# Interleaved opening, moved weight splits, crosswise level scores and thirteen unused fp32 products in a hybrid encoder on 8 cores

**Profiler page.** One profiled execution on the slowest core, in us unless ns is written; L12 is line 12 of the kernel. 1 busy time (PEld: TensorE's weight loads), 2 busy tenths in 40 slices (PEclk: granted clock), 3 DMA queues, 4 the chain that ended last, 5 costly groups with the idle time before them and its releaser, 6 DMA issues.

```text
span 607.9 us, 9519 instructions; the slowest of 8 cores (595.5 to 607.9 us)
## 1 busy us (share of the span) xinstructions
PE 558.3 (92%) x3780; PEld 490.2 (81%) x3780; DVE 403.8 (66%) x614; ACT 320.6 (53%) x414; POOL 12.4 (2%) x11
## 2 busy tenths in 40 slices
PE   3869798999999979999999999899989969999995
PEld 1248797888877778899999999688988859999884
DVE  4067766477666655487677954655779348888894
ACT  5543343333325363664734336667896167878871
POOL 0000000000000000002021100000000000000000
PEclk9979898999999989999999999899999997999998
DMA  8966885302120713307233049998589997999900
GB/s 251 331 186 187 263 275 210 138 10 71 35 70 10 256 47 139 139 1 222 88 116 139 9 140 291 344 325 314 170 323 293 342 333 273 327 341 333 360 22 35
DMA packets 21940, 117.90 MB, mean 194 GB/s; under 512 B 2168, under 2 KB 6664, under 8 KB 9096
## 3 DMA queue, kind: packets, MB, share of 16 engines
q1 hardware_dynamic: 21896, 117.30, 57.3%
HBM read 116.76 MB, written 0.53 MB: 193 GB/s over the span
## 4 chain that ended last, share of the span: by engine, by line
PE 71%; DVE 9%; DMA 9%; ACT 6%; issue 4%; SPq 1%; DVEq 0%; ACTq 0%
PE BANK L587 47%; DMA RAW<-in_stream 5%; PE PG L688 5%; DMA XT<-in_xt 3%; DVE RAW L1264 3%; PE PM L699 3%; DVE LO L537 2%; ACT HI L920 2%; PE PG L712 2%; PE BANK L610 2%; PE PG L733 2%; PE PG L760 2%; PE PG L734 2%; PE BANK L644 1%; PE PV L769 1%
## 5 line engine op out<-in xcount | busy, mean ns | idle before, releaser
L537 DVE TENSOR_TENSOR LO<-RAW,HI 128x2048 fp32r<-128x2048 f32 (+1 forms) x73 | 164.3, 2262 | 31.4 <-ACT HI L920 24.4
L587 PE MATMUL BANK<-HI,HS 128*128 128x256 f32 x880 | 165.2, 289 | 7.8 <-ACTq L996 4.3
L920 ACT ACTIVATE HI<-RAW 128x2048 fp32r<-128x2048 f32 (+1 forms) x73 | 137.9, 1895 | 32.0 <-DMA RAW<-in_stream 22.6
L587 PEld LDWEIGHTS BANK<-HI,HS 128*128 128x128 f32 x880 | 139.4, 195 | 10.4 <-ACTq L996 4.7
L587 PE MATMUL BANK<-LO,HS 128*128 128x256 f32 x440 | 125.6, 285 | 0.0
L587 PE MATMUL BANK<-HS,HI 128*128 128x512 f32 (+1 forms) x384 | 111.7, 369 | 2.4 <-DVE LO L537 2.4
L587 PEld LDWEIGHTS BANK<-LO,HS 128*128 128x128 f32 x440 | 85.7, 195 | 0.0
L587 PEld LDWEIGHTS BANK<-HS,HI 128*128 128x128 f32 x384 | 70.3, 190 | 13.0 <-DVE LO L537 2.6
L587 PE MATMUL BANK<-HS,LO 128*128 128x512 f32 (+1 forms) x192 | 70.1, 365 | 0.0
L587 PE MATMUL BANK<-HI,H2H 128*128 128x256 f32 x168 | 49.6, 295 | 4.6 <-DVE LO L537 4.6
L1264 DVE CUSTOM_DVE_ANT_0 RAW<-RAW,CB 128x1024 f32<-128x1024 f32 x36 | 44.1, 1225 | 12.6 <-DMA RAW<-in_stream 11.5
(11 more groups left out here) (269 smaller groups left out, 828.3 us busy)
## 6 DMA issues: line engine op xcount, KB each, us to landing
RAW<-in_stream SPq DMA_DIRECT2D x100, 1024.0 KB, 8.0
XT<-in_xt SPq DMA_DIRECT2D x4, 1024.0 KB, 15.8
BIAS<-in_bias SPq DMA_DIRECT2D x8, 320.0 KB, 9.6
RAW<-in_stream SPq DMA_DIRECT2D x2, 512.0 KB, 5.4
G<-gate_rows SPq DMA_DIRECT2D x2, 512.0 KB, 11.4
CSTG<-in_cst SPq DMA_DIRECT2D x1, 640.0 KB, 9.6
CB<-in_c SPq DMA_DIRECT2D x1, 512.0 KB, 3.8
XO<-in_xo SPq DMA_DIRECT2D x1, 512.0 KB, 10.6
```

The source lines that it names most:

```text
L537: ins = engine.tensor_tensor(part(LO, k, *c), part(RAW, k, *c), high_cols(p, *c).bitcast(F32), ALU.subtract)
L587: last = pe.matmul(to, l, r, start=(k == 0 and m == 0), stop=(k == n - 1 and m == 2))
L920: F(high_cols(p, 0, width), part(RAW, k, 0, width), ACT.Copy).then_inc(hi_done, 1)
```

**Starting point.**

| what | value |
|---|---|
| time, median of 3 runs | 609.95 us (609.2 to 612.56) |
| the profiled execution | 609.68 us; span of its slowest core 607.9 us |
| spans of the cores | 595.5 to 607.9 us, granted clock 0.974 to 0.98 |
| TensorE busy | 558.3 us (92%) |
| VectorE, ScalarE, GpSimd busy | 403.8 (66%), 320.6 (53%), 12.4 us (2%) |
| chain that ended last | PE 71%, DVE 9%, DMA 9%, ACT 6% |
| DMA | 117.90 MB, mean 194 GB/s |
| 290 to 360 us (levels) | TensorE busy 70.0 of 70 us; VectorE 9.5 of 10 us in 330 to 340 |
| 470 to 500 us (output, second norm) | TensorE busy 25.3 of 30 us; DMA share 1.00, 336 GB/s |
| 500 to 570 us (FFN) | TensorE busy 66.7 of 70 us; DMA share 0.94, 323 GB/s |

**Reference program.**

```python
c_act = jax.nn.silu(c)
mod = c_act @ w_ada[l] + b_ada[l]
shift1, scale1, gate1, shift2, scale2, gate2 = jnp.split(mod[:, None, :], N_MOD, axis=-1)
h = rmsnorm(x, norm1_w[l]) * (1.0 + scale1) + shift1
p = h @ w_in[l]
...
merged = (g_na * (o_na @ w_proj_na[l]) + g_gla * (o_gla @ w_proj_gla[l]) + g_hg * (o_hg @ w_proj_hgrn[l]))
x = x + gate1 * (merged @ w_out[l])
h = rmsnorm(x, norm2_w[l]) * (1.0 + scale2) + shift2
ff = (jax.nn.silu(h @ w_ffn_gate[l]) * (h @ w_ffn_up[l])) @ w_ffn_down[l]
x = x + gate2 * ff
return rmsnorm(x, final_norm_w)
```

**Patch.** Modulation of chunks 0 and 1 moves from TensorE to VectorE and that of 2 and 5 to TensorE, in pairs (2,3), (4,5), (6,7); XT is loaded ahead of the stream; piece 0 comes third in it, and VectorE makes its high part. Thirteen fp32 products whose result nobody reads run beside the norm. Later "ada" pieces are reordered. The splits of the second to fourth FFN pieces get other places. Each level's scores become one product of full width per head in place of two of half width, with each operand's halves computed from the opposite direction.

```diff
-ADA_PE = (0, 1, 3, 4, 6, 7)
-ADA_PAIR = {0: 0, 3: 1, 6: 2}
-STREAM = [("w", 0)] + [("ada", e) for e in range(NADA1)] + [("w", 1)] + [("ada", e) for e in range(8, 11)]
+ADA_PE = (2, 3, 4, 5, 6, 7)
+ADA_PAIR = {2: 0, 4: 1, 6: 2}
+STREAM = [("ada", 0), ("ada", 1), ("w", 0)] + [("ada", e) for e in range(2, NADA1)] + [("w", 1)] + [("ada", e) for e in range(8, 11)]
...
         if _e[1] in P_UP[1:4]:
-            _ahead = _e[1] - P_PR[3 + _e[1] - P_UP[0]] if _e[1] < P_UP[3] else _e[1] - P_OUT[0]
-        SPLIT_AT.append(max(_e[1] - _ahead, _from))
+            _ahead = _e[1] - (P_PR[-1] if _e[1] == P_UP[1] else P_OUT[0])
+        SPLIT_AT.append(0 if _e[1] in RAW_ONLY else max(_e[1] - _ahead, _from))
...
-LOW_AT = [min(a + 1, n) for n, a in enumerate(SPLIT_AT)]
+LOW_AT = [P_OUT[0] if n in P_UP[1:3] else min(a + 1, n) for n, a in enumerate(SPLIT_AT)]
...
     if p in P_OUT:
-        return 0
+        return P_UP[2] - P_OUT[0] if p == P_OUT[0] else 0
...
-                if s == 1:
+                if s == 0:
                     for k in range(4):
                         sp.dma_start(XT[:, 2 * k:2 * k + 2, :], xt[:, 2 * k:2 * k + 2, :]).then_inc(x_bias_ld[k], 16)
...
+        def level_half(l, d, half):
+            s = LEVELS[l]
+            return blocks(XB[(2 * l + (d != half)) % 4][:, :, :], s)[:, :, :, half * s:(half + 1) * s]
+
         def level_diff(engine, l, d):
             v, r = px_view(d, LEVELS[l])
-            own(engine, engine.tensor_tensor(blocks(XB[(2 * l + d) % 4][:, :, :], LEVELS[l]), v, r, ALU.subtract), diff_ready[d])
+            for half in range(2):
+                c = slice(half * LEVELS[l], (half + 1) * LEVELS[l])
+                own(engine, engine.tensor_tensor(level_half(l, d, half), v[:, :, :, c], r[:, :, :, c], ALU.subtract), diff_ready[d])
...
             def level_scores(l):
-                s = LEVELS[l]
                 def pairs(h, tile, rows):
-                    xf, xb = XB[2 * l % 4][rows, tile, :], XB[2 * l % 4 + 1][rows, tile, :]
-                    cut = lambda ap: ap.rearrange("p (b t) -> p b t", t=2 * s)
-                    to = cut(PG[:, head_cols(h)])
-                    pe.matmul(to[:, :, s:], xf, cut(xf)[:, :, s:], start=True, stop=True)
-                    return pe.matmul(to[:, :, 0:s], xb, cut(xb)[:, :, 0:s], start=True, stop=True)
+                    return pe.matmul(PG[:, head_cols(h)], XB[2 * l % 4][rows, tile, :], XB[2 * l % 4 + 1][rows, tile, :],
+                                     start=True, stop=True)
                 return pairs
...
+            def idle_products(n):
+                for _ in range(n):
+                    pe.matmul(PG[:, 0:256], ONES, ZERO[:, 0:256], start=True, stop=True)
...
+            idle_products(8)
+            pe.wait_ge(rstd1, 1)
+            idle_products(5)
             pe.wait_ge(c_ready, 1)
-            modulation_sums(0)
-            pe.wait_ge(rstd1, 1)
-            modulation_columns(0)
             weights(0)
             for k in range(KD):
+                first_products(k, False)
                 if k + 2 in ADA_PAIR:
                     modulation_sums(k + 2)
-                first_products(k, False)
+                first_products(k, True)
                 if k + 2 in ADA_PAIR:
                     modulation_columns(k + 2)
-                first_products(k, True)
...
-            high_part(0)
...
+            ada_rows(0)
+            ada_rows(1)
+            dve.wait_ge(raw_ld[slot_of(0)], 16 * NTH_LOAD[("w", 0)])
+            dve.tensor_copy(high_cols(0, 0, COLS), RAW[slot_of(0)][:, :]).then_inc(hi_done, 1)
             low_part(dve, 0)
+            modulation(0)
             dve.wait_ge(rstd1, 3)
...
-            scaled_chunk(0)
-            for k in range(KD):
-                if k + 1 < KD:
-                    scaled_chunk(k + 1)
-                dve.wait_ge(h_hi, k + 1)
-                own(dve, stt(HS[:, KD + k, :], XT[:, k, :], MOD[:, k:k + 1], HS[:, k, :].bitcast(F32), ALU.add, ALU.subtract), h_lo)
-                if k == 6:
+            for k in range(0, KD, 2):
+                scaled_chunk(k)
+                scaled_chunk(k + 1)
+                for j in (k, k + 1):
+                    dve.wait_ge(h_hi, j + 1)
+                    own(dve, stt(HS[:, KD + j, :], XT[:, j, :], MOD[:, j:j + 1], HS[:, j, :].bitcast(F32), ALU.add, ALU.subtract), h_lo)
+                if k == 4:
                     low_part(dve, 1)
```

More of the change, by code:

```diff
@@ L100 @@
 NADA1, NADA = 8, 24
-ADA_PE = (0, 1, 3, 4, 6, 7)
-ADA_PAIR = {0: 0, 3: 1, 6: 2}
-STREAM = [("w", 0)] + [("ada", e) for e in range(NADA1)] + [("w", 1)] + [("ada", e) for e in range(8, 11)]
-STREAM += [("w", 2)] + [("ada", e) for e in range(11, 15)] + [("w", n) for n in (3, 4, 5, 6)] + [("ada", 15), ("w", 7), ("w", 8)]
-STREAM += [("ada", 16), ("ada", 17), ("w", 9), ("ada", 18), ("w", 10), ("ada", 19)] + [("w", n) for n in range(11, 16)]
+ADA_PE = (2, 3, 4, 5, 6, 7)
+ADA_PAIR = {2: 0, 4: 1, 6: 2}
+STREAM = [("ada", 0), ("ada", 1), ("w", 0)] + [("ada", e) for e in range(2, NADA1)] + [("w", 1)] + [("ada", e) for e in range(8, 11)]
+STREAM += [("w", 2)] + [("ada", e) for e in range(11, 14)] + [("w", n) for n in (3, 4, 5, 6)] + [("ada", 14), ("w", 7), ("w", 8), ("w", 9)]
+STREAM += [("ada", 15), ("ada", 16), ("w", 10), ("ada", 17), ("ada", 18), ("ada", 19)] + [("w", n) for n in range(11, 16)]
 STREAM += [("ada", 20), ("w", 16), ("ada", 21), ("w", 17), ("ada", 22), ("w", 18), ("w", 19), ("ada", 23)]
 STREAM += [("w", n) for n in range(20, NP)]
-ADA_OUT = {8: 1.1, 9: 1.2, 10: 1.3, 11: 1.4, 12: 1.5, 13: 1.6, 14: 1.7, 15: 6.9, 16: 7.2, 17: 7.3, 18: 8.9, 19: 9.9,
+ADA_OUT = {8: 1.1, 9: 1.2, 10: 1.3, 11: 1.4, 12: 1.5, 13: 1.6, 14: 6.9, 15: 7.5, 16: 8.8, 17: 8.9, 18: 9.4, 19: 9.7,
            20: 15.1, 21: 16.1, 22: 16.8, 23: 17.5}
@@ L139 @@
         if _e[1] in P_UP[1:4]:
-            _ahead = _e[1] - P_PR[3 + _e[1] - P_UP[0]] if _e[1] < P_UP[3] else _e[1] - P_OUT[0]
-        SPLIT_AT.append(max(_e[1] - _ahead, _from))
+            _ahead = _e[1] - (P_PR[-1] if _e[1] == P_UP[1] else P_OUT[0])
+        SPLIT_AT.append(0 if _e[1] in RAW_ONLY else max(_e[1] - _ahead, _from))
         _free.append((_e[1] + 1, _k))
     elif _e[1] < NADA1:
-        _free.append((_e[1] / NADA1, _k))
+        _free.append((_e[1] / NADA1 - (_e[1] < 2), _k))
     else:
@@ L564, in _ @@
                                 pool.wait_ge(qd_in, 1)
-                            if l > 1:
-                                pool.wait_ge(pg_done, PG_AT[f"lv{l - 2}"])
+                            if l:
+                                pool.wait_ge(pg_done, PG_AT["base"] if l == 1 else PG_AT[f"lv{l - 2}"])
                             level_diff(pool, l, 0)
@@ L789, in modulation_columns @@
                     pe.wait_ge(mod_read, ADA_PAIR[n])
+                else:
+                    pe.wait_ge(rstd1, 1)
                 for j in range(4):
@@ L956, in modulation_rows @@
                 F(ROWS_IN[:, :], PG[:, 0:HALF], ACT.Copy).then_inc(sum_read, 1)
-            modulation_rows(0)
             for k in range(KD):
@@ L961, in _ @@
                 F(HS[:, k, :], XT[:, k, :], ACT.Identity, bias=MOD[:, k:k + 1]).then_inc(h_hi, 1)
-                if k + 2 in ADA_PAIR:
-                    modulation_rows(k + 2)
+                if k + 1 in ADA_PAIR:
+                    modulation_rows(k + 1)
                 if k == 5:
@@ L1096, in level_exp @@
             def level_exp(l):
[L1097 to L1102, removed]
+                for d in range(2):
+                    act.wait_ge(diff_ready[d], 2 * l + 2)
+                    step(F(level_half(l, d, 0), level_half(l, d, 0), ACT.Exp, scale=-1.0))
+                    own(act, F(level_half(l, d, 1), level_half(l, d, 1), ACT.Exp), exp_ready)
             def attend(k):
@@ L1221, in _ @@
                     preload(ACT.Silu)
-                if p in [P_NQ[0]] + P_OUT[:-1]:
+                if p in P_NQ + P_OUT[:-1]:
                     continue
@@ L1268, in modulation @@
             def modulation(e):
-                if e in ADA_PAIR:
+                if e:
                     dve.wait_ge(mod_done, ADA_PAIR[e] + 1)
@@ L1273, in modulation @@
                     own(dve, tt(two(MOD, 0), PM[:, 0:4].rearrange("p (e h) -> p e h", h=2), two(PRM, PC_BADA), ALU.add), mod_read)
-                n = 2 if e in ADA_PAIR else 1
-                if e not in ADA_PE or e in ADA_PAIR:
-                    step(stt(SCL[:, 0, e:e + n], MOD[:, 8 + e:8 + e + n], 1.0, PRM[:, PC_N1 + e:PC_N1 + e + n], ALU.add, ALU.mult))
+                step(stt(SCL[:, 0, e:e + 2], MOD[:, 8 + e:10 + e], 1.0, PRM[:, PC_N1 + e:PC_N1 + e + 2], ALU.add, ALU.mult))
             lb, lg = LB[:, 0, :], PRM[:, PC_LB:PC_LB + 8]
@@ L1293, in _ @@
                 step(stt(o, LB[:, 1, 0:4], CK[:, CK_MA + v:CK_MA + v + 1], o, ALU.mult, ALU.add))
+            ada_rows(0)
+            ada_rows(1)
+            dve.wait_ge(raw_ld[slot_of(0)], 16 * NTH_LOAD[("w", 0)])
```

(31 more changed lines are left out.)

**Outcome.** The edit saved 1.4% of the run time.

| | before | after |
|---|---|---|
| time, median | 609.86 us (609.2 to 612.56, 4 runs) | 601.76 us (599.79 to 603.67, 4 runs) |
| ratio, with its 95% interval | | 0.9863 (0.9828 to 0.9898) |
| profiled execution; span of its slowest core | 609.68 us; 607.9 us | 599.79 us; 598.0 us |
| spans of the cores | 595.5 to 607.9 us | 587.5 to 598.0 us |
| VectorE, GpSimd busy | 403.8, 12.4 us | 408.8, 17.7 us |

The change is faster by 8.1 us (1.4%), clear of its interval, where 13 us were forecast. In some executions, of the kernel before too, pairs of cores had a mean granted clock of 0.95 or less (in two traces 0.81, mostly for some 159 us), and as this was so in all ten of the first run of the variant with the late split and in all six of the variant without the unused products, their times can't be set beside the others, and the text goes by their stages.

A forecast was written before the change was run, and what follows sets the result against it. TensorE, 92% busy, was taken to bound the kernel wherever it has data. Opening 5.5, levels 6.5 and FFN start 2.5 sum to 14.5 us; less 1.5 for DMA, 13 us: 597 us, range 590 to 604.5.

The forecast's parts named there:

- The opening: Start of the kernel up to the early weight pieces: earlier products, row sums and unused products together gain 5.5 us.
- Its first half: Opening: XT loaded first, VectorE copies, subtracts and scales for piece 0; products start near 37.5 us, 1.5 us sooner.
- The second half: Opening: two vector row sums leave the loop and the next weight piece comes sooner, worth about 3 us.
- The link behind it: Opening: the low split at 100.6 us that TensorE waited for moves with VectorE's chain; no size of its own.
- The unused products: Opening: slow first products lose 2 us; the unused products run too early to save all, so 1 us counted.
- The levels: Seven levels' scores: 1.3 us saved in each, 9 us on TensorE; 6.5 kept because VectorE is 95% busy later.
- The feed-forward start: FFN start: TensorE's 4.6 us idle for a low split plus slow-clock time; 2.5 us of it counted as gain.
- The residual was feared to wait: First residual: waits 6 us for late splits, part of the strongest way to slower, 613 us; chance of slower 0.03.
- DMA taking back 1.5 us: Last third of the kernel: nearly saturated DMA takes back 1.5 us of the 14.5 us sum.

The follow-up runs named there:

- late split: Kernel after with the low split of piece 1 behind the last pair of chunks: 612.38 us, ratio 1.0039 to before; repeated 599.03 us, 0.9771.

**Why the prediction was right in direction and too large.**

**What the measured 8.1 us are.** The kernel went from 609.9 to 601.8 us. Moving the weight splits of the feed-forward (FFN) pieces into idle time is the main cause: done alone it took the kernel from 610.4 to 603.5 us (ratio 0.9881). Full-width level scores alone gave 2.9 us (0.9953). The new opening alone cost 2.7 us (1.0048, beside 612.4 us for the kernel before on another chip).

**The opening, forecast as 5.5 us, is the step that failed.** Its first half held: loading the input first and having VectorE prepare piece 0 was reckoned to start the products near 37.5 us, and they start at 36.5 on the profiled core, 3.0 us sooner as mean of the cores. (The durations it listed end at 36.8 and not at 37.5, and VectorE's copy took 1.2 us in place of 2.) The second half, "two vector row sums leave the loop and the next weight piece comes sooner, worth about 3 us", had the wrong sign. From the first product to the next weight piece, piece 1, the kernel takes 40.4 us in place of 36.0, so that piece starts 1.4 us later than before instead of sooner:

- This explains nearly all of it: the low split of piece 1 (the rest that VectorE forms of its weights) was moved from behind the last chunk's scaling to ahead of the last pair. It needs ScalarE's high part, which ScalarE makes only behind the last modulation rows. VectorE idled 3.9 us for it, split for 2.3 us, and only then scaled chunk 6; TensorE waited 2.8 us, and its clock was at 1.2 GHz for 3.4 us from 69.9 us on, behind the wait. With that one line put behind the last pair, the way to piece 1 took 36.7 us in place of 41.7, piece 1 started 4.9 us sooner and the kernel took 599.0 us against 602.7 on the same chip. (In a first run, on another chip, piece 1 started 3.3 us sooner, but pairs of cores had a granted clock of 0.95 or less, and the time was 612.4 us.) The forecast asked when the piece lands and not where in VectorE's order its split stands.
- Three modulation pairs are now summed on TensorE behind the first product, where two were, since the first pair used to be done before it. A pair costs 1.9 us of sums and 0.8 us of columns, read off the trace. The forecast has no term for it. It was not tried by itself; with the late split the way to piece 1 is only 0.7 us longer than before, so this and the gain of the two row sums together come to no more.

**The link behind it held.** That the start of the third weight piece would move with VectorE's chain is so: from the second to the third piece the kernel takes 25.4 us before and after, so a later second piece passed on its whole delay.

**The unused products, counted as 1 us.** Without them TensorE idled 8.8 us ahead of the first product instead of 3.8, and its clock was at 1.2 GHz for 10.2 us on seven cores and 6.8 on one; with them for 0 to 6.8 us. The way from the first product to piece 1 was longer by 0.7 us against one profile of the kernel after and shorter by 0.6 against the other, so no more than 1 us shows; the whole kernel's time did not settle it.

**The levels, forecast as 9 us of TensorE work of which 6.5 stay, gave 3.8.** TensorE's part was sized right: a level's scores took 1.6 to 1.7 us up to the next piece in place of 2.9, so it saves 8 to 9 us in seven levels. What VectorE takes back was mis-sized, at 2.5 us. From the fourth level on VectorE sets the pace, and 4.3 us return as waits of TensorE for it (4.5 with the levels alone). VectorE was 95% busy there before, and the change gave it more to do, for which the forecast had no term. Its products of the levels' operands (290 to 360 us; count, busy us, mean ns of one, idle us before), before:

```profile
L1401 DVE TENSOR_TENSOR XB<-XB,Q 128x384 f32<-128x384 f32 x7 | 5.1, 722 | 0.2
L1400 DVE TENSOR_TENSOR XB<-XB,Q 128x384 f32<-128x384 f32 x7 | 5.1, 722 | 0.4
...
L1401 DVE TENSOR_TENSOR XB<-XB,K 128x384 f32<-128x384 f32 x7 | 3.9, 558 | 0.2
```

and after:

```profile
L1408 DVE TENSOR_TENSOR XB<-XB,Q 128x384 f32<-128x384 f32 x14 | 11.2, 803 | 0.5
...
L1408 DVE TENSOR_TENSOR XB<-XB,K 128x384 f32<-128x384 f32 x14 | 10.1, 718 | 0.4
```

With another group of seven at 3.9 us before, the same 28 products take 21.3 us in place of 18.0, and VectorE's differences, now in halves, 6.7 in place of 5.7. Together that is 4.3 us more, 1 us of it ahead of the first level's scores. How much would have come back without it no run shows.

VectorE's and GpSimd's timelines of the kernel after show where the products lengthen:

```profile
311.12 0.56 DVE L1408 TENSOR_TENSOR XB<-XB,K 128x384 f32<-128x384 f32 x1
311.71 2.40 DVE L1408 TENSOR_TENSOR XB<-XB,Q 128x384 f32<-128x384 f32 x2
314.14 0.56 DVE L1408 TENSOR_TENSOR XB<-XB,K 128x384 f32<-128x384 f32 x1
```

```profile
311.66 2.03 POOL L557 TENSOR_TENSOR XB<-PXO 128x384 f32<-128x384 f32 x2 [6.79 <-PE PG L736]
```

Alone such a product takes 0.56 us; the two that run while GpSimd forms its differences take 1.2 us each. After, ten of the 28 take 1.1 to 1.2 us; before, two took 1.7, and GpSimd's differences, not yet in halves, took 12.2 us in place of 17.5. The Trainium skill, "SBUF — State Buffer", section "SBUF: two separate sides", says that VectorE with two operands in SBUF and a GpSimd operation that reads SBUF exclude each other from one pair of ports, the loser waiting for the whole instruction. By that rule, the trace agrees: products that overlap the differences lengthen by about 0.6 us, those that don't stay at 0.56.

**The feed-forward start, forecast as 2.5 us, gave 5.9.** TensorE's 4.6 us wait for a low split at the second FFN piece was read rightly, and it is gone. Two sizes were off. The residual was feared to wait for the moved splits; it began right behind the second (482.5 us) but caught up by its fourth part, which waits for TensorE again, so nothing was lost. And the half clock behind the old wait was underrated: 7 us held 38 matmul records before, at a granted clock of 0.59, and 61 after at 1.00, and the pieces up to the first down product take 64.3 us in place of 66.5.

**A gain that no term held, and that mostly went again.** The same set of edits holds one of ScalarE's high splits back behind the attention's second query piece; TensorE's wait for its first scores fell from 3.0 to 0.8 us on the slowest core, and the stretch before them is 1.6 us shorter. But TensorE then waits 2.0 us for that weight piece, which it did not do before, and the way from the scores to the second norm is 0.8 us longer (1.2 with the splits alone).

**DMA taking back 1.5 us.** It did not: from the second FFN piece to the last down product the kernel takes 95.8 us after and 98.0 before. The DMA share was 1.00 from 490 to 565 us, and still TensorE waited there for 0.4 us in all on the slowest core.

The errors partly cancelled, and that the time came within 5 us of the forecast is in part luck. By the stages of the profiled executions, from 13 us forecast to 10.2: the opening 7 us worse (8 by the run of the opening alone), the levels 3 worse, the feed-forward start 3 better, the DMA 1.5 better, and 2 us in stretches that the forecast did not touch. The other executions of the kernel after were slower than the profiled one, hence the 8.1 between the medians.

**What to carry to other kernels.**

In an engine's fixed order, ask of each operation that moves not only whether its data is there but what it needs from another engine, and what stands behind it: 2.3 us of work put one place too early cost 3 to 5 us. A nearly full engine beside the critical one caps what the critical one can save, all the more when the change adds to its work. A wait of TensorE can be worth more than its length: the 4.6 us ahead of the second FFN piece were followed by a stretch at 1.2 GHz, and splits moved into idle time ahead of a serial norm won 5.7 us. And a split that is held back to free one wait can come too late for the next.

**What the runs showed of the hardware.**

- A level's 32 matmul records of 64 columns took 2.91 us up to the next piece, 91 ns each; its 16 records of 128 columns 1.63 to 1.70 us, 102 to 106 ns each: halving the number at twice the width saved over 40%. Weight loads take 188 to 190 ns (median) in both. The Trainium skill, "TensorE: Matmul & The Clock Gate", section "LDWEIGHTS", has a load's time go by its columns and not by its rows; the trace agrees, with 182 to 192 ns for loads of 64 and of 128 rows, all of 128 columns, and 137 ns (median) for loads of 64 columns in another product.
- Thirteen fp32 products of 256 columns kept TensorE busy for 5.8 us; behind them it idled 3.8 us, and the clock still fell to 1.2 GHz on four of eight cores in one profile and on all eight in another.
- VectorE's copy of 128x2048 fp32 into fp32r took 1.23 us, ScalarE's 1.9 us; 2 us had been reckoned.
